# The clearing of the sample-probability buffer, moved from the first sample to the sixth

## The edit

The clearing of pB stood behind the issue of the loads for n == 4, that is behind the transposes of the first sample's keys, with a wait for the prompt's scores. It now stands behind the issue of load 13, which waits for the transposes of the sixth sample's keys (`kTb_ps` of 24 quarters); the wait for the scores is gone.

```diff
                     if n == 4:
                         pool.wait_ge(w_used, CREDIT + 2 * (G["q", l].first + G["q", l].chunks))
                     cache(n + 4)
-                    if n == 4:
-                        pool.wait_ge(s("sc_ps"), 4 * l + 4)
-                        pool.memset(pB[:], 0.0).then_inc(s("own_zero"), 1)
                 for n in range(DEC_B + 4, 2 * DEC_B):
                     pool.wait_ge(s("kTb_ps"), 32 * l + 4 * (n - 7))
                     cache(n)
+                    if n == DEC_B + 5:
+                        pool.memset(pB[:], 0.0).then_inc(s("own_zero"), 1)
```

## The program it belongs to

```python
def cross_attn(l, h, mk, mv):
    B, T, _ = h.shape
    q = (h @ w_xq[l]).reshape(B, T, X_HEADS, X_HD).astype(f32)
    s = jnp.einsum('bthd,bmhd->bhtm', q, mk.astype(f32)) * (X_HD ** -0.5)
    p = jax.nn.softmax(s, axis=-1)
    o = jnp.einsum('bhtm,bmhd->bthd', p, mv.astype(f32)).reshape(B, T, D_MODEL).astype(h.dtype)
    return o @ w_xo[l]
```

## Baseline

| | before |
|---|---|
| median of 3 runs, us | 1301.58 (1301.41 to 1303.88) |
| span of the profiled execution, us | 1301.3 |
| TensorE busy | 1186.2 us (91%) |
| VectorE busy | 765.5 us (59%) |
| ScalarE busy | 584.3 us (45%) |
| GpSimd busy | 287.0 us (22%) |

### Profiler output for the unedited kernel

How to read it: one execution, slowest core, us unless ns; L and a number is a source line. 1 busy time by engine, 2 the same in 40 slices (tenths; PEclk the granted TensorE clock), 3 DMA queues, 4 the chain that set the end, 5 groups by cost and what they waited for, 6 DMA issues and landing times.

```text
span 1301.3 us, 23005 instructions
## 1 busy us (share of the span) xinstructions
PE 1186.2 (91%) x8597; PEld 1096.6 (84%) x8597; DVE 765.5 (59%) x1018; ACT 584.3 (45%) x942; POOL 287.0 (22%) x510
## 2 busy tenths in 40 slices
PE   6999998997999999799999766799998979999998
PEld 4999897787999999699998322599996779999997
DVE  3685833437888833775545755446535367888533
ACT  5447542445666643423344221154524455666433
POOL 5001201114555520200000111003002125555400
PEclk9999999998999999899999988799998989999999
DMA  9648463842555355355344888747647524554451
GB/s 217 220 130 286 142 215 132 322 141 65 181 165 170 114 166 187 129 161 162 130 141 151 308 304 304 247 162 259 203 153 291 173 97 146 164 172 136 122 158 57
DMA packets 177587, 233.64 MB, mean 180 GB/s; under 512 B 5406, under 2 KB 153258, under 8 KB 177520
## 3 DMA queue, kind: packets, MB, share of 16 engines
q1 hardware_dynamic: 159760, 170.27, 40.9%
q0 software_dynamic: 17760, 62.42, 13.4%
HBM read 207.50 MB, written 25.16 MB: 179 GB/s over the span
## 4 chain that ended last, share of the span: by engine, by line
PE 81%; DVE 8%; DMA 4%; ACT 4%; issue 2%; POOL 0%; DVEq 0%; SPq 0%; ACTq 0%; POOLq 0%
PE ps L406 67%; PE ps L591 5%; DMA raw<-state_retention 2%; DMA out<-raw 2%; ACT wh L326 2%; DVE xT L486 1%; PE ps L1333 1%; DVE wl L329 1%; PE ps L1368 1%; PE ps L1344 1%; PE ps L1232 1%; PE ps L1317 1%; DVE rstd L447 1%; DVE raw L983 1%; DVE hl L464 1%
## 5 line engine op out<-in xcount | busy, mean ns | idle before, releaser
L329 DVE TENSOR_TENSOR wl<-raw,wh 128x2048 fp32r<-128x2048 f32 (+2 forms) x154 | 331.6, 2153 | 315.8 <-ACT wh L326 315.8
L406 PE MATMUL ps<-hh,wh 128*128 128x288 f32 x1600 | 484.7, 303 | 34.8 <-DVE hl L464 28.2
L406 PE MATMUL ps<-hl,wh 128*128 128x288 f32 x1600 | 477.5, 298 | 0.0
L406 PE MATMUL ps<-hh,wl 128*128 128x288 f32 x1600 | 475.8, 297 | 0.0
L326 ACT ACTIVATE wh<-raw 128x2048 fp32r<-128x2048 f32 (+3 forms) x154 | 277.6, 1803 | 289.5 <-PE ps L406 281.5
L406 PEld LDWEIGHTS ps<-hh,wh 128*128 128x128 f32 x1600 | 304.8, 191 | 41.4 <-issue 33.6
L406 PEld LDWEIGHTS ps<-hh,wl 128*128 128x128 f32 x1600 | 306.6, 192 | 0.0
L406 PEld LDWEIGHTS ps<-hl,wh 128*128 128x128 f32 x1600 | 306.0, 191 | 0.3
L406 PE MATMUL ps<-aH,wh 128*128 128x288 f32 x352 | 104.5, 297 | 0.0
L406 PE MATMUL ps<-aL,wh 128*128 128x288 f32 x352 | 103.8, 295 | 0.0
L406 PE MATMUL ps<-aH,wl 128*128 128x288 f32 x352 | 103.6, 294 | 0.0
(11 more groups left out here) (302 smaller groups left out, 1658.2 us busy)
## 6 DMA issues: line engine op xcount, KB each, us to landing
raw<-w_ffn_up SPq DMA_DIRECT2D x44, 1024.0 KB, 5.1
raw<-w_in_odd SPq DMA_DIRECT2D x24, 1024.0 KB, 5.2
ring<-cache_mem_k POOLq DMA_DIRECT2D x16, 1024.0 KB, 6.7
raw<-state_retention SPq DMA_DIRECT2D x16, 1024.0 KB, 6.9
out<-raw POOLq DMA_DIRECT2D x16, 1024.0 KB, 6.4
raw<-w_ffn_down SPq DMA_DIRECT2D x16, 768.0 KB, 4.4
raw<-w_in_even SPq DMA_DIRECT2D x10, 1024.0 KB, 6.1
raw<-w_ffn_down SPq DMA_DIRECT2D x16, 640.0 KB, 4.0
```

The source lines that it names most:

```text
L329: e.tensor_tensor(wl[:, c % 2, 0:kn, :], src, wh[:, c % 2, 0:kn, :].bitcast(F32), ALU.subtract).then_inc(lo_ready, 1)
L406: mm = pe.matmul(out, lhsT, rhs, start=(kc == 0 and n_k == 0 and n == 0), stop=(kc == g.nk - 1 and n_k == kn - 1 and n == 2))
```

## Expected

The prediction took a loop between TensorE, ScalarE and VectorE to bound the kernel around the change; 1.9 + 1.8 + 2.2 + 1.6 = 7.5 us gained, less 0.4, gave 1294.4 us, 8 in 10 between 1292.3 and 1298.2.

## Timing with the edit

| | before | after |
|---|---|---|
| median, us | 1300.81 (6 runs, 1297.3 to 1303.88) | 1293.01 (6 runs, 1290.3 to 1296.18) |
| span of the profiled execution, us | 1301.3 | 1290.5 |
| attention, query copy to first pB write, first layer, us | 48.78 | 45.66 |
| the same, second layer, us | 49.00 | 44.98 |

What follows compares the result with a forecast made beforehand.

Steps and rivals of the forecast that it cites:

- Once VectorE is no longer held off by the clearing, TensorE's idle time shrinks by 1.9 and 2.2 us.: First sample of each layer: without the hold-off of VectorE's scaling, TensorE's 3.73 and 4.10 us idle times shrink by 1.9 and 2.2.
- The clock no longer falls, 1.8 and 1.6 us.: Two samples behind that idle time: granted clock stays at 1.00 instead of 0.50, gaining 1.8 and 1.6 us by layer.
- At the new place up to 0.4 us of a key copy is hit in each layer; 0.4 taken off.: Clearing expected from 242.97 to 244.85, VectorE idle until 244.48: at most 0.4 us hit per layer, 0.4 deducted in all.
- Later stages move up whole.: Later stages, mostly bound by TensorE, start earlier by the whole gain; no separate size given.

## Review

### Why the prediction was right

The change made the kernel 7.8 us faster by the medians (1300.81 to 1293.01, ratio 0.9943, interval 0.9927 to 0.9958); 7.1 us were forecast (7.5 gained, 0.4 lost at the new place), and a time of 1294.4. The cause is that the clearing by GpSimd no longer falls on one 128x2 scaling by VectorE, for whose result the exponentials, the key copies and TensorE wait in turn. With a clearing put back at the old place beside the new one, all of the time came back (1300.28 us, ratio 0.9998); with the clearing left in the first sample but made to wait for that scaling, it cost nothing (1292.69 us, ratio 0.9928), and there the wait for the scores was still in.

Point by point:

- *Once VectorE is no longer held off by the clearing, TensorE's idle time shrinks by 1.9 and 2.2 us.* TensorE's wait went from 3.73 to 1.83 us in the first layer and from 4.10 to 1.65 in the second: 1.90 and 2.45.
- *The clock no longer falls, 1.8 and 1.6 us.* This step failed for the first layer: the prediction took from other idle times of 1 to 2 us, behind which the clock had stayed at 1.00, that it would not fall behind this one either. Two samples that took 9.71 us took 8.48, so it gave 1.23 us: with 1.83 us of idle time in front, the granted clock still fell (0.71 and 0.86 in the two windows behind it), only for a shorter time. In the second layer the idle time was 1.65 us, the clock stayed at 1.00, and the gain was 9.52 - 7.95 = 1.57 us. That is no threshold between 1.65 and 1.83: with the scaling done by ScalarE, an idle time of 2.97 us left the clock at 1.00 in the second layer. That the forecast held in the second layer is thus partly luck. With TensorE kept busy by 24 transposes of no use in that idle time and VectorE still held off, the clock stayed at 1.00 in both layers and the attention was 3.33 us shorter, so this half is the clock's. That shows it for the stretch only: the kernel as a whole was not faster by it (ratio 1.001, 0.9994 to 1.0025).
- *At the new place up to 0.4 us of a key copy is hit in each layer; 0.4 taken off.* It costs nothing: the copy out of PSUM that overlaps the clearing's last 0.35 us (0.37 in the second layer) takes 0.69 us, as elsewhere.
- *Later stages move up whole.* 1.90 + 1.23 + 2.45 + 1.57 = 7.15 us is the gain in the two attentions, by the traces, and the medians differ by 7.8 (by 6.7 against 29 further runs of the kernel before): nothing was given back that the measurement could show. That was not assured. Two kernels that gained 5.69 and 3.33 us in the same stretches (the scaling done by ScalarE; the 24 transposes) showed no gain as a whole, with the clock falling at another place, behind the attention, after an idle time that had left it alone before.

The gain from the first layer's clock was put 0.57 us too high; the loss on copies (0.4, measured 0) was too high as well, and the second layer's idle time gave 0.25 us more than forecast. These nearly cancel, and that is luck: the total is better than its parts.

That the clearing holds the scaling is shown by these runs; by what means is inferred: both times the scaling ends within 0.05 us of the clearing's end (223.10 and 223.08; 984.74 and 984.71). The Trainium skill, page "SBUF — State Buffer", section "Who interferes with whom", says that VectorE's second pair of SBUF ports is shared with GpSimd under an exclusive lock, so that in such an overlap one of the two waits for the whole instruction of the other; that a tensor_scalar can need the pair, a VectorE instruction with at most one SBUF input outside the two-port modes not, and that ScalarE never waits. The traces agree: the scaling, with both sides in SBUF, is held to the end; a copy out of PSUM that starts 0.35 us before the end (0.69 us) and exponentials beside the clearing (0.46 us) are not. The key copy right behind the held scaling took 2.17 us and ended with it; whether it was held itself or only stood behind the scaling, no run shows. The same section says that the order of issue decides who waits; by the records the scaling started 0.34 and 0.71 us ahead of the clearing and was held all the same. These records can't tell the order: in the second layer the distance was 0.71 us with the clearing made to wait for the scaling too, and there the scaling took 0.17 us in place of 2.62. No run here used another VectorE form in the scaling's place.

### What to carry to other kernels

A GpSimd write can hold a tiny VectorE operation until its own end, here a 1.88 us write an operation of 0.17 to 0.34 us; if that operation stands in a chain that the other engines wait for, one added wait, so that the write starts behind it, is worth as much as moving the write far away. Look for a small operation whose one instance takes many times as long as its siblings and ends when a GpSimd instruction ends. Price the idle time and the clock that falls behind it apart from each other, between two marks in the trace, and don't count the clock's part as won until whole runs show it.

### What the runs showed of the hardware that was not expected

- The length of an idle time alone does not decide whether TensorE's clock falls behind it. After the change it fell behind 1.83 us in the first layer (0.71) and not behind 1.65 us in the second; with the scaling done by ScalarE it was down at the end of 2.97 us in the first layer (0.50) and stayed at 1.00 behind the same 2.97 us in the second; behind the attention the same idle time of 1.21 us left it at 1.00 in the kernel before and saw it at 0.56 to 0.60 in two others. What decides it stays open.
- The start that the trace records for a GpSimd clearing does not tell from when VectorE is held: at a recorded distance of 0.71 us behind the scaling's start, the scaling took 2.62 us in one kernel and 0.17 us in another, which differ by one wait.
- Outside the two attentions the profiled executions differ by 8 us (1199.9 us after the change, 1202.1 with the clearing made to wait for the scaling, 1203.2 to 1203.5 in three kernels, 1208.1 with the 24 transposes), more than the whole change is worth. Most of it lies between the two attentions (708.8 to 714.9 us).
